# A hybrid decoder layer on eight cores: rotary scores on 128 rows, B's first tile before the scores, and two xs tiles split early

**Profiler page.** The page is one execution under the profiler, slowest core; times in us unless marked ns, Lnnn a source line. Parts: engine busy times, 40 slices in busy tenths (PEclk is TensorE's granted clock), DMA queues, the critical chain, the costliest instruction groups (busy, mean ns, idle before and its releaser), DMA issues.

```text
span 327.2 us, 8655 instructions; the slowest of 8 cores (312.2 to 327.2 us)
## 1 busy us (share of the span) xinstructions
PE 276.7 (85%) x3877; PEld 238.6 (73%) x3877; DVE 160.2 (49%) x352; ACT 79.3 (24%) x161; POOL 6.6 (2%) x26
## 2 busy tenths in 40 slices
PE   0889999769998999869999899996689867886872
PEld 0669868649885679769999899886687755765640
DVE  1877323151768233074888868320317333443543
ACT  3843210530224123243322010230222000110122
POOL 7000000000000000000000000000000000000000
PEclk9999999656998569969999999998969999999995
DMA  7996635630123019389121053999979999999801
GB/s 156 304 269 258 201 123 151 193 110 0 67 70 124 0 33 350 136 279 364 64 71 61 2 192 99 366 309 333 356 222 308 315 329 331 336 333 338 348 7 32
DMA packets 19038, 64.96 MB, mean 199 GB/s; under 512 B 2288, under 2 KB 2424, under 8 KB 19002
## 3 DMA queue, kind: packets, MB, share of 16 engines
q1 hardware_dynamic: 19002, 64.42, 59.9%
HBM read 64.15 MB, written 0.26 MB: 197 GB/s over the span
## 4 chain that ended last, share of the span: by engine, by line
PE 78%; DVE 8%; issue 7%; ACT 2%; DMA 2%; SPq 0%; DVEq 0%; ACTq 0%
PE ps L1525 14%; PE ps L1180 10%; PE ps L1164 8%; PE ps L1165 8%; PE ps L1166 8%; PE ps L1504 6%; PE ps L1151 3%; PE ps L1411 2%; DMA x<-x_t_d 2%; PE ps L1234 2%; PE ps L1284 2%; PE ps L1235 2%; PE ps L1493 2%; PE ps L1311 1%; DVE x_square_sum L785 1%
## 5 line engine op out<-in xcount | busy, mean ns | idle before, releaser
L1164 PE MATMUL ps<-x_hi,weights_hi 128*128 128x264 f32 (+1 forms) x208 | 64.3, 309 | 15.0 <-DVE weights_lo L750 12.5
L1165 PE MATMUL ps<-x_lo,weights_hi 128*128 128x264 f32 (+1 forms) x208 | 62.3, 299 | 0.0
L1166 PE MATMUL ps<-x_hi,weights_lo 128*128 128x264 f32 (+1 forms) x208 | 62.1, 299 | 0.0
L1525 PEld LDWEIGHTS ps<-x_t,block 128*64 128x64 f32 x1408 | 46.2, 142 | 18.9 <-issue 17.7
L1525 PE MATMUL ps<-x_t,block 128*64 128x66 f32 x1408 | 47.4, 227 | 13.5 <-issue 12.5
L1164 PEld LDWEIGHTS ps<-x_hi,weights_hi 128*128 128x128 f32 (+1 forms) x208 | 41.6, 200 | 17.4 <-DVE weights_lo L750 9.1
L1165 PEld LDWEIGHTS ps<-x_lo,weights_hi 128*128 128x128 f32 (+1 forms) x208 | 41.8, 201 | 0.1
L1166 PEld LDWEIGHTS ps<-x_hi,weights_lo 128*128 128x128 f32 (+1 forms) x208 | 41.6, 200 | 0.0
L1102 DVE TENSOR_SCALAR ffn_conv<-ps,halved_gate_taps 128x64 f32<-128x64 f32 x22 | 6.6, 340 | 37.6 <-PE ps L1525 37.6
L1504 PE MATMUL ps<-block,act 128*64 128x512 f32 x88 | 22.5, 623 | 2.0 <-DVE act L1118 2.0
L901 DVE SCALAR_TENSOR_TENSOR conv<-xpad,halved_taps,conv 128x528 f32<-128x528 f32 x30 | 23.1, 769 | 1.1
(11 more groups left out here) (240 smaller groups left out, 418.6 us busy)
## 6 DMA issues: line engine op xcount, KB each, us to landing
block<-w_up_d SPq DMA_DIRECT2D x44, 512.0 KB, 11.5
block<-w_dn_d SPq DMA_DIRECT2D x22, 512.0 KB, 12.0
block<-w_out_d SPq DMA_DIRECT2D x16, 512.0 KB, 8.5
block<-w_z_d SPq DMA_DIRECT2D x8, 512.0 KB, 4.6
block<-w_xs_d SPq DMA_DIRECT2D x8, 512.0 KB, 6.3
x<-x_t_d SPq DMA_DIRECT2D x8, 264.0 KB, 7.9
block<-w_uq_d SPq DMA_DIRECT2D x4, 512.0 KB, 12.7
block<-w_q_d SPq DMA_DIRECT2D x4, 384.0 KB, 11.6
```

The costliest lines, as they stand in the source:

```text
L1164: mm(out, hi[:, w], xhi[:, k, c0:c1], start=k == 0, stop=False)
L1165: mm(out, hi[:, w], xlo[:, k, c0:c1], start=False, stop=False)
L1166: ins = mm(out, lo[:, w], xhi[:, k, c0:c1], start=False, stop=k == KD - 1)
L1525: ins = mm(ps[half * H:(half + 1) * H, (6, 2)[t // 2] + c % 2, t % 2 * WIN:(t % 2 + 1) * WIN], w[:, w0:w0 + H], x2t[:, k, :], start=k == 0 ...
```

**Timings so far.**

- median of 2 runs: 329.4 us (329.38 to 329.42)
- the profiled execution: 328.95 us
- its span on the slowest core (core 6): 327.2 us
- spans of all cores: 312.2 to 327.2 us
- TensorE busy on core 6: 276.7 us (85%)
- VectorE, ScalarE busy: 160.2 us (49%), 79.3 us (24%)
- transfers: 64.96 MB, 199 GB/s over the span
- chain that ended last: PE 78%, DVE 8%, issue 7%

**Task.**

```python
q_c, kv_c, k_pe, z, xbc, dt_raw = split_cols(rms_norm(h) @ w_in, (384, 256, 64, 1024, 1536, 16))
# attention, 8 heads
q = einsum('blr,rhd->blhd', rms_norm(q_c), w_uq)            # 128 plain and 64 rotary columns per head
q_pe = apply_rope(q[..., 128:]);  k_pe = apply_rope(k_pe)   # [x1*cos - x2*sin, x1*sin + x2*cos]
s = (q_nope . k_nope + q_pe . k_pe) * SCALE, masked;  p = softmax(s);  o = p @ v
# SSD, 16 heads in 2 groups
xs, B, C = split(silu(causal_dwconv(xbc, 4 taps)))
dt = softplus(dt_raw + dt_bias);  Acs = cumsum(dt * A)
y = sum_s exp(Acs_l - Acs_s) (C_l . B_s) dt_s xs_s + C . state * exp(Acs) + D * xs
y = rms_norm(y * silu(z))
h = h + rms_norm(concat(rms_norm(o), y) @ w_out)
h = h + rms_norm((silu(conv(hn @ w_up)_gate) * conv(hn @ w_up)_value) @ w_down)
```

**Modification.** Five things change, all between the query's up-projection and the first xs tile.

- **Rotary scores.** The rotated keys are copied, exchanged and negated, to partitions 64 to 127 of `k_pe_t`: two matmuls with `swap` into banks 2 and 3, and one copy with scale -1 on ScalarE. The rotary up-projection makes two plain copies of the 64 columns, one for each half of the partitions, and VectorE multiplies both with cos and sin in one operation, without the sum. The sum happens in the scores: their rotary matmul now has 128 rows.
- **Decay sums** (`dt_sums`) stand between the rotary and the plain chunks.
- **B0 first.** B0 is split before the latents of the queries, and its tile runs ahead of scores(0), into banks 0 and 1 instead of 6 and 7; B1 runs ahead of scores(1). VectorE convolves B0 before the loop over r, and B1 still at r=1.
- **Decay operands in two parts.** dt*A is split (`da_hi`, `da_lo`), the moving operand becomes two, in buffers of their own, and `masked_segments` and `sums_to_all` use rounded matmuls, two for each FP32 one. `scores(4)` moves ahead of `sums_to_all(0)`, and `turn_when_ready(2)` and (3) move ahead of the segments or behind the sums.
- **xs0 and xs1** are split before and after z's tanh, on ScalarE and VectorE, instead of after the attention's squares. `z_silu` gets another place in memory for that.

```diff
-        TILES = [("kd", 80, 0), ("kv0", P, 2), ("kv1", P, 0), ("B0", P, 6), ("B1", P, 6)] + \
+        TILES = [("kd", 80, 0), ("kv0", P, 2), ("kv1", P, 0), ("B0", P, 0), ("B1", P, 6)] + \
...
@@ ScalarE
             rstd(two(rstd_kv[:, :]), pair(0), 1.0 / R_KV, s_rkv)
+            act.wait_ge(s_kpesw, 1)
+            sc.activation(two(kpe_t[ROPE:P, :]), ps[ROPE:P, 2:4, 0:HALF], ACT.Copy, scale=-1.0).then_inc(s_kpe2, 1)
             act.wait_ge(s_qss, 1)
...
+            upper_upto(SPLIT_AT["B0"])
             sc.preload_act_table(ACT.Tanh)
...
-                if r == 1:
+                if r == 0:
                     tanh_of("B0")
...
+            upper_upto(SPLIT_AT["xs0"])
             act.wait_ge(*used("z7"))
             sc.activation(zs[:, :, :].rearrange("p (a t) q -> p a (t q)", a=2), pair(3), ACT.Tanh, scale=0.5).then_inc(s_ztanh, 1)
+            upper_upto(SPLIT_AT["xs1"])
...
@@ VectorE
+            ve.tensor_copy(da_hi[:, :], smt[0:WIN, PAST, 32:48]).then_inc(s_dahi, 1)
+            dve.wait_ge(s_dahi, 1)
+            ve.tensor_tensor(da_lo[:, :], smt[0:WIN, PAST, 32:48], da_hi[:, :].bitcast(F32), ALU.subtract).then_inc(s_dahi, 1)
...
-            for dst, r in ((qpe, slice(0, ROPE)), (qpetmp, slice(ROPE, P))):
-                step(ve.tensor_tensor(dst[:, :].rearrange("p (a h q) -> p a h q", a=2, q=WIN),
-                                      ps[r, 4:6, 0:HALF].rearrange("p a (h q) -> p a h q", q=WIN),
-                                      rope_w[r, :].unsqueeze(1).unsqueeze(1).broadcast_to([ROPE, 2, HEADS // 2, WIN]), ALU.mult))
-            done()
-            ve.tensor_tensor(qpe[:, :], qpe[:, :], qpetmp[:, :], ALU.add).then_inc(s_qpe, 1)
+            ve.tensor_tensor(qpe[:, :].rearrange("p (a h q) -> p a h q", a=2, q=WIN),
+                             pair(2).rearrange("p a (h q) -> p a h q", q=WIN),
+                             rope_w[:, :].unsqueeze(1).unsqueeze(1).broadcast_to([P, 2, HEADS // 2, WIN]), ALU.mult)\
+                .then_inc(s_qpe, 1)
...
+            lower_upto(SPLIT_AT["B0"])
             dve.wait_ge(s_kvhi, 1)
             dve.wait_ge(s_kvturn, 1)
...
-            ve.tensor_tensor(acs_mov, over_h(upto[:, :]), over_l(smt[0:WIN, PAST, 32:48]), ALU.mult).then_inc(s_amov, 1)
+            lower_upto(SPLIT_AT["B1"])
+            dve.wait_ge(s_dahi, 2)
+            for dst, src in ((acs_hi, da_hi), (acs_lo, da_lo)):
+                ve.tensor_tensor(dst[:, :, :], over_h(upto[:, :]), over_l(src[:, :].bitcast(F32)), ALU.mult).then_inc(s_amov, 1)
...
-            lower_upto(SPLIT_AT["B1"])
...
+            convolve("B0")
             for r in range(RT):
...
                 if r == 0:
-                    convolve("B0")
+                    silu("B0")
                 if r == 1:
-                    silu("B0")
                     convolve("B1")
...
+            lower_upto(SPLIT_AT["xs0"])
...
+            lower_upto(SPLIT_AT["xs1"])
...
@@ TensorE
             pe.wait_ge(s_kpe, 1)
+            for h, (c0, c1) in enumerate(WHOLE):
+                ins = mm(ps[ROPE:P, 2 + h, 0:HALF], swap[:, :], kpe_t[0:ROPE, c0:c1], start=True, stop=True)
+            ins.then_inc(s_kpesw, 1)
+            def dt_sums():
+                pe.wait_ge(s_dtm, 1)
+                pe.wait_ge(s_gpost, 1)
...
-                            cols, first, last = slice(h % 4 * WIN, (h % 4 + 1) * WIN), k == 0 and h % 4 == 0, k == KQ - 1 and h % 4 == 3
-                            w0, q = h * ROPE, ROPE // 2
-                            mm(ps[0:ROPE, 4 + h // 4, cols], w[:, w0:w0 + ROPE], q_c[:, k, :], start=first, stop=last)
-                            mm(ps[ROPE:ROPE + q, 4 + h // 4, cols], w[:, w0 + q:w0 + ROPE], q_c[:, k, :], start=first, stop=last)
-                            ins = mm(ps[ROPE + q:P, 4 + h // 4, cols], w[:, w0:w0 + q], q_c[:, k, :], start=first, stop=last)
+                            for half in range(2):
+                                ins = mm(ps[half * H:(half + 1) * H, 4 + h // 4, h % 4 * WIN:(h % 4 + 1) * WIN],
+                                         w[:, h * ROPE:(h + 1) * ROPE], q_c[:, k, :], start=k == 0 and h % 4 == 0,
+                                         stop=k == KQ - 1 and h % 4 == 3)
...
                     chunk += 1
+                    if chunk == KQ:
+                        dt_sums()
+                        pe.wait_ge(s_kpe2, 1)
...
-                    mm(ps[0:WIN, 6 + b, 0:4 * WIN], ones[0:WIN, 0:WIN], acs_mov[:, h:h + 4, :], start=True, stop=False)
+                    mm(ps[0:WIN, 6 + b, 0:4 * WIN], ones_r[:, 0:WIN], acs_hi[:, h:h + 4, :], start=True, stop=False)
+                    mm(ps[0:WIN, 6 + b, 0:4 * WIN], ones_r[:, 0:WIN], acs_lo[:, h:h + 4, :], start=False, stop=False)
...
-                    ins = mm(ps[:, 6 + b, 0:4 * WIN], ones[0:WIN, :], acs_mov[:, h:h + 4, :], start=True, stop=True)
+                    mm(ps[:, 6 + b, 0:4 * WIN], ones_r[:, :], acs_hi[:, h:h + 4, :], start=True, stop=False)
+                    ins = mm(ps[:, 6 + b, 0:4 * WIN], ones_r[:, :], acs_lo[:, h:h + 4, :], start=False, stop=True)
...
+            tile("B0")
             pe.wait_ge(s_kvlo, 1)
             pe.wait_ge(s_qllo, KKV)
-            pe.wait_ge(s_amov, 1)
             scores(0)
-            tile("B0")
+            tile("B1")
+            pe.wait_ge(s_evac, TILE["B0"] + 1)
             scores(1)
             turn_when_ready(0)
-            pe.wait_ge(s_evac, TILE["B0"] + 1)
-            tile("B1")
             pe.wait_ge(s_exp, 1)
             scores(2)
             turn_when_ready(1)
...
             scores(3)
+            turn_when_ready(2)
             pe.wait_ge(s_conv, CONVS.index("C1") + 1)
+            pe.wait_ge(s_amov, 2)
             masked_segments(0)
-            turn_when_ready(2)
+            pe.wait_ge(s_exp, 3)
+            scores(4)
             pe.wait_ge(s_dect, 1)
             sums_to_all(0)
-            pe.wait_ge(s_exp, 3)
-            scores(4)
+            turn_when_ready(3)
             pe.wait_ge(s_ctwe, 1)
             masked_segments(1)
-            turn_when_ready(3)
```

38 lines of the change are left out of this document (22 added, 16 removed).

**Predicted.** TensorE was taken to bound nearly everything after the front, VectorE close behind in the scores. Core 6's xs tiles end at 176.5, plus 130 behind them is 306.5; 1.75 and 0.45 more make 308.7, rounded to 308, range 300 to 315.

**Effect.** The kernel now needs 4.3% less time.

The kernel after takes 313.96 us (median of 11 runs, 310.52 to 315.56); the kernel before, run beside it, 328.41 (10 runs). The ratio is 0.957, 95% interval 0.953 to 0.962: 4.3% faster. The forecast was 308, range 300 to 315. In some executions of any kernel the cores of one die run at a lower granted clock and the time is some per cent longer; ratios leave these out, and where too few others were left, a run's median and extremes are given and the spans of its profiled execution decide.

What follows compares the result with a forecast made beforehand.

Steps and rivals of the forecast that it cites:

- Rotary projection: Rotary part of the query projection: 72 matmuls become 48 in pairs, plus two swap matmuls; 11.98 to 3.98, 8.0 us less.
- The five pieces: Tiles B0 and B1, scores(0), scores(1) and a turn: done at 73.5 instead of core 6's 91.77, 18.3 us less.
- Latent projection and B0: Front: latent projection starts at 53.1 instead of 61.12, taking 2.0 not 3.80 us; B0 near 55.4, wait 3.3 becomes 0.3.
- Scores on 128 rows: Ten rotary matmuls of the scores take 0.495 instead of 0.62 us each: 1.2 us less, with ends 0 and 1.8.
- The loop: After scores(1) VectorE needs 12.7 us, to 85.7, TensorE 9.4; TensorE waits 3.3, mostly just before the first segments.
- Clock: Waits between 82 and 95 us halve the clock, giving back 5.3: scores(4) 2.5, segments and sums 0.3, z 2.5.
- xs7 ends: End of the xs tiles: all cores get there together at 176.5 us, from xs0's end at 125.7 plus 50.8.
- Rival 2: Front: the slowest core's clock falls early, half clock from 48 us; some 5 us reaches the end, 313 us; chance 0.18.
- Behind the xs tiles: Stretch from the xs tiles to the end: 130 us taken for the slowest core; beyond 133 the prediction is wrong.
- rival 4: Weight stream behind the xs tiles slows with eight cores in step: slower than before, 339 us at 220 GB/s; chance 0.03.
- rival B: Follow-up theory for the stretch behind the xs tiles: eight cores reach the weight stream together and blocks land late; no chance given.
- The sum: Whole kernel: 176.5 plus 130 is 306.5; with 1.75 around the span and 0.45 to the median, 308.7, rounded to 308.

Runs made afterwards that it cites:

- the early convolution: The kernel after with VectorE's convolution of B1 one turn of the loop earlier (behind the probabilities of r=0, not r=1): 310.15 us, ratio 0.936.
- the wait filled: The kernel after with 20 rounded matmuls of 264 columns into an unused bank, in the wait ahead of the first segments: median 309.89 us.
- the shift by 44 records: The kernel after with 22 FP32 matmuls (44 records) on constants ahead of the first x block: median 315.68 us, profiled 310.36.
- the quarter loads: The kernel after with out and up blocks loaded to a quarter of their columns, their matmuls reading that quarter: 297.23 us, ratio 0.888.

**Why the prediction was right or wrong.**

- **Rotary projection** 11.98 to 3.98: right to the digit (1.03 + 2.95).
- **The five pieces.** The 18.3 is read from 73.5 against 91.77; its list of parts adds up to 18.4, and scores(0) with B0 comes to 5.0 by the rows, not 5.3. Nothing later rests on the list.
- **Latent projection and B0.** Forecast to start at 53.1 and near 55.4 with hardly a wait; measured 52.9 and 55.0 on core 5, at most 55.4 and 57.6.
- **Scores on 128 rows.** 0.45 in place of the 0.495 taken: ten save 1.7 us, not 1.2. The rule of the Trainium skill (TensorE: Matmul & The Clock Gate, "Why this matters for your kernels") that few rows cost as much as 128 does not hold for these FP32 matmuls: 0.62 on 64 rows, 0.45 on 128. Why the fewer rows took longer no run shows.
- **The loop.** VectorE's convolution of C1 holds TensorE 2.3 us ahead of the first segments (forecast 3.3), and the early convolution shows that it is the cause. First segments at 86.4 in the mean, forecast 85.7.
- **Clock.** The fall came where it was forecast, on all cores, but smaller: from the first segments to z 10.5 us, forecast 12.2 with the fall, and 8.4 with the wait filled, forecast 9.4 without it. So the fall cost 2.1 there, not 2.8, and filling the wait showed 2.3 of the 5.3 us in all. Z to xs0 took 21.8 in the mean (19.4 without the fall), of which 0.9 (1.7 on core 5) is a wait for instructions that the prediction did not have.
- **xs7 ends** at 176.4 on the slowest core, forecast 176.5; that the figures meet to 0.1 is luck, as the errors in the loop and in z cancelled.
- **Rival 2**, an early fall: five cores dipped in 44 to 52 us and were back by 52; it cost at most the 2 us by which their latent projection was late.
- **Behind the xs tiles** is the term that missed: "I take 130 for the slowest". It took 135.6, past the 133 that the prediction named as the point where it would be wrong. Its mean grew by 6.7 us (126.4 to 133.1). 3.7 of it is more pauses at piece bounds, and the shift by 44 records and the quarter loads show that this part is the latency of instructions; rival 4 looked for a danger here, but in the rate of the blocks. Some 1.5 lies ahead of the FFN beside a lower clock (0.89 in the mean, 0.93 before), and 1.5 in the FFN. The cause of these 3 us stays open: with the shift the pauses went back to the 3.7 of before, but the clock (0.88) and the FFN's 1.5 did not. Cores that reach the stream closer together, rival B, are not ruled out for that part.

The sum is then 308.7 + 5.6 = 314.3, against 313.75 profiled and a median of 313.96. The front gained 18.1 us in the mean and the end gave 6.7 back.

**What to carry to other kernels.**

A pause marked "issue" that returns every 127 matmul records, at the same record numbers on every core, is TensorE waiting for its own instructions. Where small matmuls run densely under a full weight stream their number is a cost of its own, and an edit far ahead moves the bounds, so shift the count with some matmuls ahead of the first tile before judging such an edit by its time. Put a side engine's work (here B1's convolution) under the first tile that covers it, and before moving work that seems free, ask whom it covers.

**What was not expected of the hardware.**

- Instructions travel beside the weights: 30 packets of 16 KB. The next one started 4.4 to 4.9 us after a bound at 292 to 323 GB/s on the queues, 0.5 to 3.5 us at 159 (core 5).
- Twenty matmuls whose result nobody reads, in a wait of 2.3 us, kept the clock at 2.4 GHz and brought z 2.3 us forward.
- 22 matmuls in front of the first tile, no use but to move the count, shortened the mean stretch behind the xs tiles by 3.3 us.
- In front of the first tile an FP32 matmul of 16 columns took as long as one of 64, 0.43 us.
